# An encoder layer on eight cores: order of the first weight loads, of block 1's root row, and of the last block's gates

### What does this kernel compute?

```python
def encoder_layer(x, c, w_ada, b_ada, g_pre, g_post, w_in, na_rpb, sw_sink, w_pa, w_pb, w_out):
    ada = jnp.einsum('bd,de->be', jax.nn.silu(c), w_ada) + b_ada
    shift, scale, gate = jnp.split(ada[:, None, :], 3, axis=-1)
    h = rms_norm(x, g_pre) * (1 + scale) + shift
    proj = jnp.einsum('bsd,de->bse', h, w_in)
    qa, ka, va, za, qb, kb, vb, zb, ga, gb = jnp.split(proj, cuts, axis=-1)
    oa = neighbourhood_attention(qa, ka, va, na_rpb) * jax.nn.silu(za)     # 8 rows x 16 columns, learned bias
    ob = sliding_window_attention(qb, kb, vb, sw_sink) * jax.nn.silu(zb)   # |t-s| <= 128, ALiBi, sink
    merged = (jax.nn.sigmoid(ga) * jnp.einsum('bse,ed->bsd', oa, w_pa)
              + jax.nn.sigmoid(gb) * jnp.einsum('bse,ed->bsd', ob, w_pb))
    y = jnp.einsum('bsd,de->bse', merged, w_out)
    return x + gate * rms_norm(y, g_post)
```

### What does the change do?

Six things move. (1) GpSimd issues the load of the value weights directly behind that of the key weights; the load of the grid masks comes after the value weights have landed. (2) SyncE issues two of the four bias tables only once the query weights have landed. (3) The loads of block 2's x, two bias exponentials and the later tables move some steps into block 0. (4) For block 3, whose features are made during block 1, the root row's load is asked for at step 9 in place of 7, two loads of XT later, and the multiplications M at steps 14 to 16 in place of 9 to 15. (5) In the last block seven gates run before the last turns, their tanh kept in eight places in x's space (XT) instead of two; the products then alternate with the gates that are left, and three outputs are begun with six of eight chunks before the last two chunks are awaited. (6) The stores of the last block are issued by SyncE, and the sums of its last two tiles have their own columns.

```diff
@@ -81,11 +81,12 @@
     out = {}
     j = k + 2
     if J_XT <= j <= n_tb:
-        for si, item in ((1, ("SQ", j, 2)), (2, ("XQ", j, 3)), (4, ("SQ", j, 3)), (4, ("RS", j)), (5, ("RW", j)), (7, ("RB", j))):
+        late = j == J_XT
+        for si, item in ((1, ("SQ", j, 2)), (2, ("XQ", j, 3)), (4, ("SQ", j, 3)), (4, ("RS", j)), (5, ("RW", j)), (9 if late else 7, ("RB", j))):
             out.setdefault(si, []).append(item)
         for c in range(4):
-            out.setdefault((0, 2, 3, 6)[c], []).append(("XT", j, c))
-            out.setdefault(9 + 2 * c, []).append(("M", j, c))
+            out.setdefault((0, 2, 6, 7)[c] if late else (0, 2, 3, 6)[c], []).append(("XT", j, c))
+            out.setdefault((14, 15, 15, 16)[c] if late else 9 + 2 * c, []).append(("M", j, c))
     j = k + 3
     if J_XT <= j <= n_tb:
         for si, item in ((17, ("XQ", j, 0)), (19, ("SQ", j, 0)), (20, ("XQ", j, 1)), (22, ("SQ", j, 1)),
@@ -104,7 +105,7 @@
     order += four("KA", 0) + four("VA", 0)[0:2] + four("T", 1)
     order += [("VA", 0, 2), ("bias", 0), ("bias", 1), ("tables", 0), ("VA", 0, 3), ("tables", 3)]
     order += [("KA", 1, 0), ("tables", 1), ("KA", 1, 1), ("tables", 4), ("QA", 0, 0), ("QA", 0, 1)]
-    order += [("tables", 2), ("tables", 5)] + four("X", 2)
+    order += [("tables", 2), ("tables", 5)]
     lagging = []
     turns = []
 
@@ -156,14 +157,16 @@
         norms = spread_norms(k, n_tb)
         if old:
             for t in range(4):
-                o = 2 if k == 0 else 0
+                o = 3 if k == 0 else 0
                 norms.setdefault(o + 1 + 3 * t, []).append(("NS", k + 2, t))
                 norms.setdefault(o + 2 + 3 * t, []).append(("NC", k + 2, t))
         if k == 0:
-            norms.setdefault(0, []).append(("bias", 2))
-            norms.setdefault(1, []).append(("bias", 3))
+            for i in range(4):
+                norms.setdefault(1 + i // 2, []).append(("X", 2, i))
+            norms.setdefault(2, []).append(("bias", 2))
+            norms.setdefault(3, []).append(("bias", 3))
             for i, piece in enumerate((6, 9, 7, 10, 8, 11)):
-                norms.setdefault(1 + i, []).append(("tables", piece))
+                norms.setdefault(3 + i, []).append(("tables", piece))
         total = sum(weight(f) for f in fills)
         done = 0.0
         n_na = 16
@@ -173,7 +176,7 @@
                 return False
             if f[0] == "Z" and any(w[1][1] < f[1] for w in turns):
                 return False
-            if f[0] == "T" and si < (14 if k == 0 else 12):
+            if f[0] == "T" and si < (15 if k == 0 else 12):
                 return False
             if f in first_fills:
                 return True
@@ -202,10 +205,15 @@
                 order.append(fills.pop(0))
         order += fills
     last = h_items(n_tb - 1)
-    for i in range(LAG):
-        value_step()
-        order.append(last.pop(0))
-    order += [w[1] for w in turns] + last + out_items(n_tb - 1)
+    gates = [it for it in last if it[0] == "G"]
+    products = [it for it in last if it[0] == "P"]
+    value_step()
+    order += gates[0:2]
+    value_step()
+    order += gates[2:6] + [w[1] for w in turns] + gates[6:7]
+    for n, it in enumerate(products):
+        order += [it] + gates[7 + n:8 + n]
+    order += out_items(n_tb - 1)
 
     out = []
     due = None
@@ -402,7 +410,7 @@
     mT = sb("mT", [128, 8, 512], BF16)
     GG = sb("GG", [128, D])
     t1 = sb("t1", [128, D])
-    small = sb("small", [128, 192])
+    small = sb("small", [128, 200])
     mod = sb("mod", [128, 2, 8, 8])
     idb = sb("idb", [128, 128], BF16)
 
@@ -457,6 +465,7 @@
     d_xr = [sem("d_xr%d" % j) for j in range(NXR)]
     d_y = [sem("d_y%d" % j) for j in range(NXR)]
     d_yl = [sem("d_yl0"), sem("d_yl1")]
+    d_ye = sem("d_ye")
     d_gst, d_gp8 = sem("d_gst"), sem("d_gp8")
     d_ggd, d_gg = sem("d_ggd"), sem("d_gg")
     s_memset, s_idb, s_smc, s_es, s_silu, s_mod = (sem(n) for n in ("memset", "idb", "smc", "es", "silu", "mod"))
@@ -514,8 +523,27 @@
         else:
             e.wait_ge(s_hT, C.hT["H", j, 7])
 
+    def y_sums(i):
+
+        return SM_END + 4 * (i % 2) if i >= n_own - 2 else SM_Y + 4 * (i % 2)
+
+    def th_place(i):
+
+        item = C.th_item[i]
+        if item[0] == "G" and item[1] == n_tb - 1:
+            return 2 + (2 * item[2] + item[3]) % 8
+        return i % 2
+
+    def th_tile(i):
+        n = th_place(i)
+        return th[:, n, :] if n < 2 else XT_f[:, (n - 2) * 512:(n - 1) * 512]
+
     def th_taken(i):
-        item = C.th_item[i]
+
+        same = [j for j in range(i) if th_place(j) == th_place(i)]
+        if not same:
+            return None
+        item = C.th_item[same[-1]]
         if item[0] == "Z":
             return s_sz, C.sz[item]
         return s_m, 16 * item[1] + 2 * item[2] + item[3] + 1
@@ -612,6 +640,16 @@
                     m = e.transpose(out=bank[:, kc2 * 512 + t * 128:kc2 * 512 + (t + 1) * 128],
                                     in_=xn[:, t, kc * 128:(kc + 1) * 128], identity=idb[:])
             m.then_inc(s_fill, 1)
+
+        def outputs(item, a, b):
+            _, k, t, half = item
+            w = unit_of_work(item)
+            bank = bank_of(item) if a == 0 else MM[C.fill[item] % NMM]
+            for kc in range(a, b):
+                m = e.matmul(bank[:, :], lhsT=mT[:, kc, t * 128:(t + 1) * 128], rhs=w[:, kc, :], start=(kc == 0),
+                             stop=(kc == 7))
+            if b == 8:
+                m.then_inc(s_fill, 1)
 
         def turn(item):
             _, k, kind, t = item
@@ -763,15 +801,21 @@
                                  start=(c == 0), stop=(c == 3))
                 m.then_inc(s_fill, 1)
             elif what == "Y":
-                t = item[2]
-                w = unit_of_work(item)
-                bank = bank_of(item)
-                for kc in range(8):
-                    if t == 0 and item[3] == 0 and kc >= 5:
-                        e.wait_ge(s_mT, 8 * k + kc + 1)
-                    m = e.matmul(bank[:, :], lhsT=mT[:, kc, t * 128:(t + 1) * 128], rhs=w[:, kc, :], start=(kc == 0),
-                                 stop=(kc == 7))
-                m.then_inc(s_fill, 1)
+                n = 2 * item[2] + item[3]
+                if k < n_tb - 1:
+                    if n == 0:
+                        e.wait_ge(s_mT, 8 * (k + 1))
+                    outputs(item, 0, 8)
+                elif n == 0:
+                    begun = [("Y", k, 0, 0), ("Y", k, 0, 1), ("Y", k, 1, 0)]
+                    e.wait_ge(s_mT, 8 * k + 6)
+                    for it in begun:
+                        outputs(it, 0, 6)
+                    e.wait_ge(s_mT, 8 * k + 8)
+                    for it in begun:
+                        outputs(it, 6, 8)
+                elif n >= 3:
+                    outputs(item, 0, 8)
             elif what == "turn":
                 turn(item)
             elif what == "qk":
@@ -905,13 +949,16 @@
             elif what in ("Z", "G"):
                 i = C.th[item]
                 bank = filled(item)
-                if i >= 2:
-                    e.wait_ge(*th_taken(i - 2))
-                e.activation(out=th[:, i % 2, :], in_=bank[:, :], func=AF.Tanh, scale=0.5).then_inc(s_th, 1)
+                taken = th_taken(i)
+                if taken:
+                    e.wait_ge(*taken)
+                if th_place(i) >= 2:
+                    e.wait_ge(s_hT, C.hT["H", n_tb, 7])
+                e.activation(out=th_tile(i), in_=bank[:, :], func=AF.Tanh, scale=0.5).then_inc(s_th, 1)
             elif what == "Y":
                 t, half = item[2], item[3]
                 i = 4 * k + t
-                sy = SM_Y + 4 * (t % 2)
+                sy = y_sums(i)
                 bank = filled(item)
                 if i >= 2:
                     e.wait_ge(s_ry, i - 1)
@@ -1146,7 +1193,7 @@
                 e.wait_ge(s_th, i + 1)
                 if k > 0:
                     e.wait_ge(s_oT, C.oT["turn", k - 1, zi, 3 if zi else 0])
-                e.scalar_tensor_tensor(out=sz[:, 4 * zi + t, :], in0=th[:, i % 2, :], scalar=1.0,
+                e.scalar_tensor_tensor(out=sz[:, 4 * zi + t, :], in0=th_tile(i), scalar=1.0,
                                        in1=MM[C.fill[item] % NMM][:, :], op0=ALU.add, op1=ALU.mult).then_inc(s_sz, 1)
             elif what == "P":
                 fc, pi = item[2], item[3]
@@ -1155,7 +1202,7 @@
                 if 8 * k + fc > 0:
                     e.wait_ge(s_mT, 8 * k + fc)
                 bank = filled(item)
-                e.scalar_tensor_tensor(out=m12[:, pi, :], in0=th[:, i % 2, :], scalar=1.0, in1=bank[:, :], op0=ALU.add,
+                e.scalar_tensor_tensor(out=m12[:, pi, :], in0=th_tile(i), scalar=1.0, in1=bank[:, :], op0=ALU.add,
                                        op1=ALU.mult).then_inc(s_m, 1)
             elif what == "Y":
                 t, half = item[2], item[3]
@@ -1173,7 +1220,7 @@
             elif what == "res":
```

(17 more changed lines are left out.)

### Where does the old version spend its time?

The page is one execution under the profiler, slowest core; times in us unless marked ns, Lnnn a source line. Parts: engine busy times, 40 slices in busy tenths (PEclk is TensorE's granted clock), DMA queues, the critical chain, the costliest instruction groups (busy, mean ns, idle before and its releaser), DMA issues.

```text
span 2574.3 us, 57240 instructions; the slowest of 8 cores (2545.7 to 2574.3 us)
## 1 busy us (share of the span) xinstructions
PE 2505.6 (97%) x18512; PEld 1313.0 (51%) x18512; DVE 1527.3 (59%) x2874; ACT 1273.0 (49%) x2108; POOL 420.8 (16%) x565
## 2 busy tenths in 40 slices
PE   4999999999999999999999999999999999999998
PEld 1453554644555545555544556445546455555443
DVE  1655555667555566665556667555557575555773
ACT  3553545555454545454545454545555554544442
POOL 1002120211111111212121212120212111111122
PEclk8999999999999999999999999999999999999999
DMA  9989865655565565656474747566556566664444
GB/s 254 235 248 237 245 213 178 197 194 195 192 214 188 191 204 181 213 177 217 173 234 149 239 161 230 180 208 201 194 191 197 189 197 199 198 205 157 161 167 147
DMA packets 106892, 511.75 MB, mean 199 GB/s; under 512 B 14352, under 2 KB 14576, under 8 KB 84080
## 3 DMA queue, kind: packets, MB, share of 16 engines
q1 hardware_dynamic: 53328, 322.29, 37.2%
q0 software_dynamic: 25488, 98.99, 12.7%
q10 hardware_dynamic: 27792, 86.82, 12.2%
HBM read 466.44 MB, written 57.22 MB: 203 GB/s over the span
## 4 chain that ended last, share of the span: by engine, by line
PE 92%; DMA 3%; ACT 1%; issue 1%; DVE 1%; POOL 0%; SPq 0%; ACTq 0%; DVEq 0%; POOLq 0%
PE MM L596 30%; PE MM L601 13%; PE MM L762 11%; PE MM L772 10%; PE MM L586 7%; PE MM L576 6%; PE S L645 4%; PE OB L682 3%; PE S L652 3%; PE OB L693 2%; PE MM L745 1%; PE MM L622 1%; DMA wbuf<-w_ada 1%; ACT hT L852 1%; DMA wbuf<-w_VA 1%
## 5 line engine op out<-in xcount | busy, mean ns | idle before, releaser
L596 PE MATMUL MM<-hT,wbuf 128*128 128x512 bf16 x3584 | 865.5, 386 | 5.3 <-ACT hT L852 4.5
L932 ACT ACTIVATE PT<-S 128x1024 bf16<-128x1024 f32 (+1 forms) x560 | 538.5, 962 | 245.3 <-PE S L645 138.7
L910 ACT ACTIVATE th<-MM 128x512 f32<-128x512 f32 x480 | 286.9, 598 | 578.5 <-PE MM L596 366.0
L596 PEld LDWEIGHTS MM<-hT,wbuf 128*128 128x128 bf16 x3584 | 324.3, 99 | 386.3 <-issue 94.7
L601 PE MATMUL MM<-hT,wbuf 128*128 128x256 bf16 x3072 | 374.4, 276 | 2.7 <-ACT hT L852 1.5
L1288 POOL TENSOR_TENSOR mT<-m 128x512 bf16<-128x512 f32 x160 | 211.1, 1319 | 818.5 <-DVE m L1158 818.5
L976 DVE TENSOR_TENSOR PT<-PT,TS 128x1024 bf16<-128x1024 bf16 x230 | 160.4, 697 | 299.6 <-ACT PT L932 299.5
L601 PEld LDWEIGHTS MM<-hT,wbuf 128*128 128x128 bf16 x3072 | 290.4, 99 | 58.0 <-issue 21.5
L762 PE MATMUL MM<-oT,wbuf 128*128 128x512 bf16 x1280 | 317.3, 384 | 1.0 <-DVE oT L1200 1.0
L772 PE MATMUL MM<-wbuf,mT 128*128 128x512 bf16 x1280 | 302.3, 380 | 0.8 <-POOL mT L1288 0.8
L1158 DVE SCALAR_TENSOR_TENSOR m<-th,MM 128x512 f32<-128x512 f32 x320 | 211.5, 684 | 100.0 <-PE MM L762 99.4
(11 more groups left out here) (134 smaller groups left out, 2296.5 us busy)
## 6 DMA issues: line engine op xcount, KB each, us to landing
wbuf<-bf_H SPq DMA_DIRECT2D x152, 768.0 KB, 5.8
xr<-xe POOLq DMA_DIRECT2D x80, 512.0 KB, 4.8
y<-xr POOLq DMA_DIRECT2D x79, 512.0 KB, 4.4
wbuf<-bf_OUT SPq DMA_DIRECT2D x38, 1024.0 KB, 6.2
XQ<-xe ACTq DMA_DIRECT2D x73, 512.0 KB, 4.3
XT<-xt ACTq DMA_DIRECT2D x72, 512.0 KB, 7.9
wbuf<-bf_QA SPq DMA_DIRECT2D x19, 1024.0 KB, 6.3
wbuf<-bf_KA SPq DMA_DIRECT2D x19, 1024.0 KB, 6.0
```

The costliest lines, as they stand in the source:

```text
L596: m = e.matmul(bank[:, :], lhsT=w[:, kc, c0:c0 + 128], rhs=hT[:, kc, o:o + 512], start=(kc == 0), stop=(kc == 7))
L910: e.activation(out=th[:, i % 2, :], in_=bank[:, :], func=AF.Tanh, scale=0.5).then_inc(s_th, 1)
L932: e.activation(out=pt, in_=sc, func=AF.Exp).then_inc(s_exp, 1)
```

### How fast was the old version?

| | |
|---|---|
| median of 3 runs | 2554.34 us (2552.55 to 2840.18) |
| the profiled execution | 2575.91 us, span of its slowest core 2574.3 us |
| spans of the cores | 2545.7 to 2554.5 us (cores 0 to 3), 2567.1 to 2574.3 us (cores 4 to 7) |
| TensorE busy | 2505.6 us (97%) |
| VectorE, ScalarE, GpSimd busy | 1527.3, 1273.0, 420.8 us |
| 40 to 60 us | TensorE busy 10.38 us, granted clock 0.74, DMA share 1.01 |
| 60 to 80 us | TensorE busy 14.85 us, granted clock 0.72, DMA share 1.01 |
| 200 to 300 us | TensorE busy 94.04 us, granted clock 0.94 |
| 2500 to 2520 us | TensorE busy 17.83 us, granted clock 0.91 |
| 2540 to 2560 us | TensorE busy 19.16 us, granted clock 0.97 |
| 2560 to 2575 us | TensorE busy 4.72 us, granted clock 0.80 |
| waits of TensorE, 2480 to 2575 us | 1.1 (oabS), 1.0 (oT), 0.8 (mT), 0.6 us (oabS) |

### What did the forecast say?

TensorE, busy for 97% of the span, was taken as the bound, so only its gaps and slow stretches could be won: start 3 + block 1 8 + end 3 = 14 us, 13 kept, giving 2541 us, range 2532 to 2551 us.

### Did it help?

New time over old: 1.0107, so slower.

The changed kernel takes 2581.35 us (median; 2579.56 to 2791.95), the kernel before took 2554.34 us. The ratio is 1.0107, 95% interval 1.0078 to 1.0136: about 27 us slower. The profiled execution's slowest core has a span of 2580.0 us. In some executions the cores of one die show a lower clock and take longer; the ratios leave these out, and of the profiled execution of before, where it was cores 4 to 7, only cores 0 to 3 serve for comparison of times (spans of 2545.7 to 2554.5 us, core 1 the longest).

The account below looks back on a forecast made before the run.

Parts of the forecast that it names:

- The end, predicted as 3 us won: Last 95 us: gates fill about 2.7 of 3.5 us of waits, products cost 1 to 2, stores give about 2; net 3.
- the waits for the turns: Last 95 us: TensorE's waits are 3.5 us in all; gates ahead of the turns fill about 2.7 of them.
- the products that follow one another without gates: Before the output: each chunk's VectorE products and GpSimd sum (2.7 us) outlast TensorE's two products (1.7 us), costing 1 to 2 us.
- Its strongest way to a slower time: Keys and value weights land late, norms and query weights stop TensorE some 10 us, block 3's features delayed: about 2563 us.
- The store term: Tail: SyncE takes the stores GpSimd issued between roots (0.5 and 0.65 us a tile), about 2 us off behind TensorE's end.
- Block 1, predicted as 8 us won: Later root row and multiplications remove TensorE's 5.7 us stop behind VectorE's division; half-clock matmuls give about 3 us; together 8.
- Start, predicted as 3 us won: TensorE's 6.8 us wait for value weights shrinks as they land 4 to 6 us earlier; about 2 us wait appears; net 3.
- the 4 to 6 us forecast: Start: value weights, issued at once behind the key weights, should land 4 to 6 us earlier.
- The expected wait at the query weights: Start: GpSimd issues the query weights later, perhaps by 8 us, so about 2 us of wait should appear there.

### Why was the prediction wrong?

**The main cause.** The changed kernel is 27 us slower because, in the last block, seven gates run ahead of the products. The weights of a chunk (its two gates and two products) sit in one of four slots, and a slot comes free only with the chunk's last product. Seven gates touch the weights of chunks 0 to 3, so all four slots are held. From then on the gate right behind the last product of chunk n needs the weights of chunk n + 4, whose load can only then be issued. On the slowest core the load takes 4.3 to 4.6 us and TensorE stands for it: four waits, 19.1 us, then 2.7 us for the output weights. The matmuls behind each of the four waits run at half speed (eight in 3.35 to 3.57 us, not 1.73; granted clock 0.70 between 2500 and 2520 us). Between the last scores and the end, TensorE's waits on that core add up to 23.1 us, against 2.6 us on a core of the kernel with only the last block's order put back, and the same number of matmuls keeps it busy for 72.4 against 61.1 us, 11.2 us more, 7.1 of them in the four gates. 20.5 + 11.2 = 31.7 us, and the two cores' stretches are 102.4 and 70.6 us, 31.8 us apart. In the median over the cores it is 100.3 us with the early gates and 70.6 us with the order put back. The kernel before with the early gates alone took 1.0123 times its time, with the same four waits.

The dose shows the same. With six gates ahead, one gate and one product (2.6 us) lie between release and use: four waits of 2.2 to 2.6 us on the slowest core, last stretch 81.4 us. With five ahead, 5.2 us lie between: waits for the chunks' weights of 0 to 2.8 us in all, last stretch 71.4 us, time equal to before (0.9998). So it is neither bandwidth (the DMA share is 0.31 to 0.42 in these windows) nor the tanh tiles in x's space, but when the load is issued. The wait for the output weights doesn't follow this dose: it is still 1.8 to 2.8 us on seven of eight cores with six gates ahead and 2.2 to 2.7 us on four with five, as with either lead the last products come without gates between them: with five ahead, 4.7 us of work stand between the issue and the use of a load that took 6.9 and 7.1 us on the two cores with the longest of these waits. The Trainium skill, "DMA: Bandwidth & Descriptors", section "Anatomy of one DMA — SWDGE (gpsimd) path", says that DMA engines do not wait on semaphores, as any such wait sits on the issuing sequencer; the trace agrees, with SyncE's issue at 2499.15 us just behind the product, and the data 4.3 us behind that.

**The end, predicted as 3 us won: the step that failed.** The prediction filled the waits for the turns with gates (right: 2.1 us of them are gone) and charged the products that follow one another without gates with 1 to 2 us (a wait of 0.9 us for VectorE measured). It took the weights for present. It never asked which buffer the early gates hold and when it comes free, and so missed 21.8 us of waits for weights and 11.2 us of slow matmuls. Its strongest way to a slower time named only the start and block 3's features. The store term was under-sized: begun outputs and stores by SyncE together brought 74.4 - 70.6 = 3.8 us, against 2 us predicted for the stores and 0.8 us of wait that the begun outputs hide.

**Block 1, predicted as 8 us won: the mechanism was right, the gain was not there.** With the root row asked for later, VectorE no longer waits for it, and TensorE's stop of 1.3 to 9.0 us behind VectorE's division is gone; so is a second stop, of 4.9 and 5.6 us on two cores of the kernel before, behind ScalarE's tanh (ScalarE itself had waited 9.2 and 9.9 us there for the roots' way to DRAM). But with this part alone TensorE waited 6.5 to 10.2 us for the gate weights' first loads in the same 100 us, on every core. In this stretch each of them is loaded, cast, and stored again, while the DMA engines are busy at a share of 0.87 to 1.02 (200 to 260 us). The last load was issued at 223.97 us on the slowest core, against 238.06 us on the slowest of cores 0 to 3 of before, and both were in at 251 us; over the cores it was issued some 10 us earlier behind the gate product of block 1 and landed no earlier. The stop had hidden a transfer limit that lay just behind it. From that gate product to the sliding window's value product near 310 us the time was 117.2 to 120.3 us, against 116.5 to 123.0 us before. The kernel's time with this part alone was 0.9986 of before (0.9954 to 1.0019): anything from 12 us won to 5 us lost, so the 8 us are not refuted by the time, but by the stretch they are. The failed step is the sum that took a removed wait for a gain and put the wait for the gate weights, which lay just behind it, at nothing.

**Start, predicted as 3 us won: nothing won.** The value weights did land earlier, at 56.9 us against 63.0 us on the slowest core compared, at the upper end of the 4 to 6 us forecast, and TensorE's wait for them is gone. But block 1's x, whose loads run beside theirs, lands later (the last quarter took 19.3 us, not 14.5). ScalarE waits for x, in order, ahead of its copy of the key features, and TensorE waits 3.7 us for that copy: the first value product starts at 62.00 us against 63.25 us. The expected wait at the query weights did not appear. The price was paid by x, which the prediction had not priced, and it was paid twice: with the start's part alone the last quarter of block 2's x took 31.6 to 38.9 us on the eight cores, not 9.3 to 12.6 as before. On the slowest core ScalarE waits 4.5 us for it, its tanh comes late, VectorE's division behind that comes late, and TensorE stops for 4.6 us near 128 us. None of the 24 cores of the three kernels with the old start has this stop; with the start's part alone seven of eight have one of 0.8 to 4.6 us. Which of the start's moves (value weights, tables, x itself) delays x is not shown, as no run takes them apart.

The Trainium skill, "DMA: Bandwidth & Descriptors", section "Issuing engines are not separate DMA queues", says that transfers started by different engines run on the same 16 DMA engines and interleave; the trace agrees, with a DMA share of 0.98 between 40 and 60 us, x issued by ScalarE and the weights by GpSimd. With the start's part alone the time was 1.0006 of before (0.9967 to 1.0045).

**What stays open.** With only the last block's order put back the kernel equals before (0.9999, 0.9988 to 1.0010), although its last stretch is 3.8 us shorter on the median core. The metric is the slowest core, and there the gate product of block 1 came at 200.1 us, against 193.1 us for the latest of cores 0 to 3 of before. The new start spreads the cores more, and the stop behind block 2's x goes with it: of the 40 cores of the five kernels with the new start, twelve don't have the stop, and their gate products come at 185.6 to 193.2 us; fifteen stop for 3 us or more, and theirs come at 193.4 to 201.1 us. Why this x takes three times as long to land, and longer on one core than on another, is not shown; the DMA share between 80 and 120 us is 1.00 to 1.02 with the start's part alone and was 0.90 to 0.98 before. Nor is it shown why the stretch behind the gate product takes 2.2 us more in the median than before (120.7 against 118.5 us) with the start and the root row both changed, as with either alone it takes 118.9 and 119.0 us.

### What carries over to other kernels?

Moving the first half of a stage ahead of its second half lengthens the life of everything that the stage holds. Before doing so count the buffers: with N slots and a lead of N - 1/2 stages, each new load is issued at the moment its data is needed, and its full latency (here 4.8 us of wait) plus the slow matmuls behind it (here about 2.4 us) is paid per stage. And before counting a removed wait as won, look at what else is near its limit in that stretch: in block 1 here, at a DMA share of 0.87 to 1.02, loads issued some 10 us earlier landed no earlier, and TensorE met them a few us later. And when first loads are put in another order where the DMA engines are busy, ask which load lands later for it and who waits for that one: here the stop moved from the value weights to x.

### What did the runs show that was not expected?

With seven gates ahead a wait of 4.6 to 4.9 us was followed by half-speed matmuls each time on the slowest core (eight in 3.35 to 3.57 us). With six gates ahead there are 32 waits of 1.7 to 3.0 us on the eight cores; 25 of them were followed by full speed and seven by eight matmuls in 2.63 to 3.50 us as the timeline writes it (1.89 at full speed). The length of the wait alone doesn't part them: full speed stood behind one of 2.64 us, and 2.63 us of matmuls behind one of 2.01 us. Per us of wait for loads and products in the tail, with the 2.1 us of filled waits added back, the long waits cost (102.4 - 70.6 + 2.1) / (21.8 + 0.9) = 1.5 us each, the short ones, on the slowest core with six gates ahead, (81.6 - 70.6 + 2.1) / (9.5 + 1.4) = 1.2.
